# The mean square after the output projection from one summed tile, and the feed-forward's output in five PSUM banks

**Profiler page.** How to read it: one execution, slowest core, us unless ns; L and a number is a source line. 1 busy time by engine, 2 the same in 40 slices (tenths; PEclk the granted TensorE clock), 3 DMA queues, 4 the chain that set the end, 5 groups by cost and what they waited for, 6 DMA issues and landing times.

```text
span 296.8 us, 5702 instructions; the slowest of 8 cores (294.9 to 296.9 us)
## 1 busy us (share of the span) xinstructions
PE 273.1 (92%) x2166; PEld 228.8 (77%) x2166; DVE 127.4 (43%) x301; ACT 82.5 (28%) x119; POOL 10.5 (4%) x43
## 2 busy tenths in 40 slices
PE   0599899999989997999899999999999999999991
PEld 0366565465655676599799999999999899899991
DVE  2113365859278387668945321111111111211155
ACT  2246663022677667696114100000000000000011
POOL 2000000010101200000100000000000000000000
PEclk9999999999999999999999999999999999999998
DMA  6999999999999328999999999999999988920001
GB/s 162 313 330 312 346 335 337 322 333 318 330 349 336 115 60 254 285 299 317 341 328 348 345 342 336 346 342 339 336 326 299 282 265 220 282 75 3 0 2 75
DMA packets 12747, 79.25 MB, mean 267 GB/s; under 512 B 1440, under 2 KB 3632, under 8 KB 6704
## 3 DMA queue, kind: packets, MB, share of 16 engines
q1 hardware_dynamic: 12400, 78.51, 81.9%
q10 hardware_dynamic: 288, 0.35, 0.3%
q0 software_dynamic: 32, 0.02, 0.0%
HBM read 78.02 MB, written 0.85 MB: 266 GB/s over the span
## 4 chain that ended last, share of the span: by engine, by line
PE 67%; DVE 10%; DMA 6%; issue 5%; SPq 4%; ACT 4%; DVEq 1%; ACTq 0%
PE psum L629 20%; PE psum L645 20%; PE psum L429 10%; DMA ring<-scales 6%; PE psum L476 5%; PE psum L606 5%; PE psum L448 4%; DVE xc L975 3%; SPq L299 2%; SPq L305 2%; PE psum L516 1%; DVE row L945 1%; ACT xc L718 1%; DVE ig L1011 1%; ACT aa L747 1%
## 5 line engine op out<-in xcount | busy, mean ns | idle before, releaser
L629 PE MATMUL psum<-hf,ring 128*128 128x138 f32 x512 | 63.2, 280 | 0.0
L429 PE MATMUL psum<-hm,w_xr_sb 128*128 128x344 f32 x192 | 61.7, 469 | 1.5 <-DVEq L955 1.5
L629 PEld LDWEIGHTS psum<-hf,ring 128*128 128x128 f32 x512 | 61.5, 189 | 0.8 <-issue 0.8
L645 PE MATMUL psum<-hidden,ring 128*128 128x136 f32 x512 | 61.8, 279 | 0.0
L645 PEld LDWEIGHTS psum<-hidden,ring 128*128 128x128 f32 x512 | 60.4, 190 | 0.1
L429 PEld LDWEIGHTS psum<-hm,w_xr_sb 128*128 128x128 f32 x192 | 36.2, 194 | 21.9 <-issue 5.7
L1193 DVE TENSOR_TENSOR pre<-psum,rs 128x272 f32<-128x272 f32 x16 | 7.1, 442 | 81.9 <-PE psum L629 81.7
L838 ACT ACTIVATE sq_own<-x 128x408 f32<-128x408 f32 (+1 forms) x3 | 1.5, 506 | 120.0 <-DVE x L1053 120.0
L487 PE MATMUL psum<-hm,ring 128*128 128x138 f32 x192 | 23.2, 281 | 0.6 <-DVEq L983 0.6
L487 PEld LDWEIGHTS psum<-hm,ring 128*128 128x128 f32 x192 | 22.8, 189 | 1.2 <-issue 1.1
L448 PE MATMUL psum<-ring,silu 128*32 128x256 f32 x320 | 19.3, 382 | 0.0
(11 more groups left out here) (134 smaller groups left out, 203.5 us busy)
## 6 DMA issues: line engine op xcount, KB each, us to landing
ring<-pieces SPq DMA_DIRECT2D x32, 1024.0 KB, 15.2
ring<-pieces SPq DMA_DIRECT2D x15, 2048.0 KB, 16.2
xin<-x SPq DMA_DIRECT2D x8, 516.0 KB, 14.2
ring<-scales SPq DMA_DIRECT2D x8, 512.0 KB, 12.1
w_xr_sb<-w_xr SPq DMA_DIRECT2D x8, 256.0 KB, 19.4
x<-x SPq DMA_DIRECT2D x1, 544.0 KB, 16.5
y<-y_out SPq DMA_DIRECT2D x2, 272.0 KB, 2.5
gates_sb<-gates SPq DMA_DIRECT2D x1, 512.0 KB, 20.4
```

The costliest lines, as they stand in the source:

```text
L429: last = mm(bank[:, i, :], w_xr[:, k, P * j:P * j + P], hm[:, k, XG * i:XG * i + XG], start=k == 0, stop=k == KD - 1)
L629: last = mm(bank_at(6 + b % 2)[:, EXT * c:EXT * c + EXT], w[:, k, P * c:P * c + P], hf[:, k, :], start=k == 0 and (b > 0 or c == 0), stop= ...
L645: last = mm(out_tile(o), w[:, c, P * o:P * o + P], hidden[:, b % 2, c, :], start=b == 0 and c == 0 and o % 3 == 0, stop=final and c == 1, ...
```

**Old kernel.**

| what | value |
|---|---|
| time, median of 3 runs | 298.99 us (298.70 to 299.12) |
| the profiled execution: its own time | 298.38 us |
| the profiled execution: span of its slowest core | 296.9 us |
| busy over the span: TensorE, VectorE, ScalarE | 92%, 43%, 28% |
| TensorE busy from 172 to 200 us of the span | 28.00 of 28.00 us, granted clock 1.00, DMA share 1.00 |
| TensorE busy from 240 to 284 us | 44.00 of 44.00 us, granted clock 1.00, DMA share 0.36 |
| TensorE busy from 284 to 297 us | 6.39 of 13.00 us, granted clock 0.84, DMA share 0.11 |

**Reference program.**

```python
def rms_norm(x, g):
    return x * lax.rsqrt(jnp.mean(x * x, axis=-1, keepdims=True) + EPS) * g

x = x + gt_m * (merged @ w_out[l])
hf = rms_norm(x, g_ffn[l]) * (1.0 + sc_f) + sh_f
x = x + gt_f * (jnp.square(jax.nn.relu(hf @ w_ff1[l])) @ w_ff2[l])
...
y = rms_norm(x, g_final)
```

**Patch.** VectorE adds the eight tiles of squares to one in three additions (four tiles and four, two and two, one and one), and TensorE makes one product with the mean, once the last addition is done. The eight tiles of the feed-forward's output, before in three banks as 3, 3 and 2 (as those of the output projection still are), stand in five banks as 2, 2, 2, 1 and 1. VectorE waits for each bank's last tile before it reads the bank, and ScalarE's last squares are parts of 4, 3 and 1 tiles instead of 3, 3 and 2.

```diff
-          ("mix", (6,)), ("out", (3, 4, 5)), ("ss_sg", (1,)), ("ss_o", (2,)), ("y", (3, 4, 5)), ("gt_f", (1,)),
-          ("ss_y", (0,))]
+          ("mix", (6,)), ("out", (3, 4, 5)), ("ss_sg", (1,)), ("ss_o", (2,)), ("y", (3, 4, 5, 0, 1)), ("gt_f", (2,)),
+          ("ss_y", (2,))]
...
+OUT_AT = [(3 + o // 3, o % 3) for o in range(KD)]
+Y_AT = [(3, 0), (3, 1), (4, 0), (4, 1), (5, 0), (5, 1), (0, 0), (1, 0)]
+
+X2_PARTS = ((0, 4), (4, 7), (7, 8))
...
-                        last = mm(out_tile(o), w[:, c, P * o:P * o + P], hidden[:, b % 2, c, :],
-                                  start=b == 0 and c == 0 and o % 3 == 0, stop=final and c == 1, skip_group_check=True)
+                        last = mm(tile_at(Y_AT[o]), w[:, c, P * o:P * o + P], hidden[:, b % 2, c, :],
+                                  start=b == 0 and c == 0 and Y_AT[o][1] == 0, stop=final and c == 1, skip_group_check=True)
...
-            sum_own("ss_o", sq_own, KD, mean_x, {4 * i: (S["x1_sq"], i + 1) for i in range(2)})
+            sum_own("ss_o", sq_own, 1, mean_x, {0: (S["x1_sq"], 5)})
...
-            sum_own("ss_y", sq_own, KD, mean_x, {3 * i: (S["x2_sq"], i + 1) for i in range(3)})
+            sum_own("ss_y", sq_own, KD, mean_x, {k0: (S["x2_sq"], i + 1) for i, (k0, _) in enumerate(X2_PARTS)})
...
-            for i in range(3):
-                k1 = min(3 * i + 3, KD)
+            for k0, k1 in X2_PARTS:
                 act.wait_ge(S["x2_done"], k1)
-                s.activation(sq_own[:, 3 * i:k1, :], x1[:, 3 * i:k1, :], ACT.Square).then_inc(S["x2_sq"], 1)
+                s.activation(sq_own[:, k0:k1, :], x1[:, k0:k1, :], ACT.Square).then_inc(S["x2_sq"], 1)
...
+            for i, n in enumerate((4, 2, 1)):
+                dve.wait_ge(S["x1_sq"], i + 2)
+                v.tensor_tensor(sq_own[:, 0:n, :], sq_own[:, 0:n, :], sq_own[:, n:2 * n, :], ALU.add).then_inc(S["x1_sq"], 1)
             inverse("ss_o", N_O)
...
-                if o % 3 == 0:
-                    dve.wait_ge(S["y_full"], min(o + 3, KD))
+                if Y_AT[o][1] == 0:
+                    dve.wait_ge(S["y_full"], max(i for i in range(KD) if Y_AT[i][0] == Y_AT[o][0]) + 1)
                 residual("y", o, "gt_f", S["x2_done"])
```

More of the change, by code:

```diff
@@ L245, in build_program, with tile_at @@
         bank_at = lambda b: psum[:, 512 * b:512 * b + 512]
+        def tile_at(place):
+            bank, n = place
+            return bank_at(bank)[:, OWN * n:OWN * n + OWN]
         def three(name, n):
@@ L517, in sum_own @@
                 last.then_inc(full_of(use), 1)
-            def out_tile(i):
-                return bank_at(USE["out"][0] + i // 3)[:, OWN * (i % 3):OWN * (i % 3) + OWN]
             def inputs(j, *ks):
@@ L605, in _ @@
                             pe.wait_ge(S[name], k - k0 + 1)
-                        last = mm(out_tile(o), w[:, k, P * (o % 4):P * (o % 4) + P], merged[:, k, :],
+                        last = mm(tile_at(OUT_AT[o]), w[:, k, P * (o % 4):P * (o % 4) + P], merged[:, k, :],
                                   start=k == 0 and o % 3 == 0, stop=k == KD - 1, skip_group_check=True)
@@ L1048, in residual @@
             def residual(name, o, gate, done):
-                b = USE[name][0] + o // 3
-                src = psum[:, 512 * b + OWN * (o % 3):512 * b + OWN * (o % 3) + OWN]
+                src = tile_at((OUT_AT if name == "out" else Y_AT)[o])
                 for c, t0, t1 in PARTS:
```

**Effect.** Run time stayed within half a per cent, down by 0.35%.

| | before | after |
|---|---|---|
| time, median | 298.99 us (298.65 to 299.24, 5 runs) | 297.82 us (297.20 to 298.13, 5 runs) |
| the profiled execution: its own time, span of its slowest core | 298.38, 296.9 us | 297.23, 295.7 us |
| TensorE busy, and number of its matmul instructions | 273.1 us, 2166 | 271.9 us, 2152 |
| VectorE busy | 127.4 us | 128.7 us |

The ratio is 0.9965, with a 95% interval of 0.9949 to 0.9981: 1.17 us faster, and clear of no difference. 297.3 us was forecast, with a range of 296.8 to 298.0. Every time and ratio in this document leaves out one slow execution of the kernel with the banks and parts alone: it took 342.68 us, with granted clocks of 0.825 to 0.874 on cores 0 to 3, where the other cores had 0.99.

What follows compares the result with a forecast made beforehand. From 162 us to the last output tile gapless TensorE was taken as the bound, so matmuls removed there move the end: 298.99 - 1.3 (sum) - 0.4 (end) = 297.3 us, within 296.8 to 298.0.

Steps and rivals of the forecast that it cites:

- The matmuls and the wait: At the norm's sum: 14 of 16 matmuls leave TensorE's queue, 1.62 us, less 0.3 us waiting for VectorE: 1.3 us gained.
- the estimate for 136 columns: At the norm's sum: VectorE's last dependent addition, over 136 columns, was put at about 0.3 us.
- No new wait: After the norm's sum: first hidden block comes as far behind the sum as before, 3.5 us after next block's input starts.
- The end: VectorE's last residual add: four tiles left instead of five, 0.35 us, plus 0.05 us from smaller last squares: 0.4 us gained.
- the smaller last part: At the end: last squares shrink from 272 to 136 columns, one tile summed behind them instead of two; 0.05 us counted.
- The way to slower: TensorE's wait ahead of the one product lowers its granted clock: 2 us of work lost, 299.3 us; chance of slower 0.02.
- The main step: At the norm's sum: fewer matmuls in TensorE's queue, less the wait for VectorE's additions, gain 1.3 us.
- the two other steps: No new wait at the first hidden block, and a gain of 0.4 us at the kernel's end.

**Why the time fell by 1.2 us, and why 1.7 had been forecast.**

**The main cause is TensorE's queue at the norm's sum.** Before the change TensorE is busy for all of the 122 us from 162 to 284 us of the span, at granted clock 1.00, so what is taken out of its queue comes off the end. The long stretch behind the sum kept its length: from the first output product to the start of the last two output blocks it took 108.92 us before and 108.93 after. Fourteen of the sum's sixteen matmuls left the queue, 0.116 us each, 1.62 us. For this the product waited 0.29 us for VectorE's last addition, and the two matmuls that were left took 0.31 us from the first to the next block's first, where they take 0.23 without the wait. 1.62 - 0.29 - 0.08 = 1.25 us, which is what the second block moved forward. With the additions alone the kernel ran at 0.9968 of the time before (0.9955 to 0.9980), with the whole change at 0.9965 (0.9949 to 0.9981), and with the five banks and the new parts of squares alone at 1.0004 (0.9995 to 1.0013).

The forecast was 1.3 us at the sum and 0.4 us at the end, 1.7 in all. Its steps one by one:

**The matmuls and the wait: right, but the size of the wait in part by luck.** The forecast took 1.62 us for the matmuls and 0.3 for the wait, 1.3 us. Measured were 1.25. The three additions lasted from 164.83 to 166.51, 0.73, 0.44 and 0.30 us; the estimate for 136 columns, about 0.3, held. Ahead of each addition the forecast put 0.17 us, and the trace shows about 0.1, so that the last one ended 3.92 us behind the first block's first matmul instead of 4.09. But the product started only 0.14 us after that end, for which the forecast had nothing. The two errors cancel: the product started at 4.06. The 0.08 us that the two matmuls took longer from a standing start were not in the forecast either.

**"No new wait" at the first hidden block: wrong, by 0.20 us.** The first hidden block is the input of the first output product. The forecast said that the first output product would find its input as early as before and wait for nothing new. It looked at the data. The hidden block came as far behind the sum as before, and that was so: its last operation ends 3.51 us behind the second block's first matmul in both kernels. What it left out is what stands in TensorE's own queue between that wait and the first product. The output now lies in five banks, and the kernel waits, one instruction each, until the earlier contents of these banks are read: one such instruction became three. The trace shows them on the queue that loads the weights (the line of the wait is L235 before and L241 after). Before, over 171 to 172 us (duration ns as min/median/max, then first and last start):

```profile
L235 PEldq EVENT_SEMAPHORE  x1: 51/51/51, 171.6 to 171.6; - x1
```

After, over 170 to 171.2 us:

```profile
L241 PEldq EVENT_SEMAPHORE  x3: 51/51/51, 170.7 to 170.9; - x3
```

All had long been fulfilled (VectorE's last reading of these banks ended at 163.89, 6.8 us before), and each still took its turn, about 0.1 us from one to the next. They stood behind the wait on the hidden block, where the queue had run dry, so nothing hid them. With the three moved among the matmuls of the second block the product started 3.78 us after that block's start instead of 4.08, and the scaled output came 0.33 us earlier. With the five banks and the old sum of eight products the first output product also came at 4.09: the loss belongs to the banks and not to the shorter sum. The Trainium skill, in "Perfetto Trace Analysis", section "Identifying Dependency Chains", says that an instruction which waits on several engines may have EventSemaphore instructions with the further conditions put ahead of it. The rows above are such instructions ahead of the output product, here written by the kernel itself, and here they have a price.

**The end: 0.4 us forecast, 0.23 measured.** Two tiles to a bank instead of three let VectorE start the residual add 0.47 us earlier and end it 0.40 us earlier; 0.35 was forecast. The two more waits lengthened the add by 0.07 us, from 3.43 to 3.50, and not by 0.1. The step that failed is that this would pass through to the root whole, with 0.05 us more for the smaller last part. The chain does not run through the last tile of the residual. Before, it left VectorE after the sixth tile, with ScalarE's second part of squares and five tiles of products behind it. The change made the second part tiles five to seven, so it waited for the seventh tile instead: it started 8.11 us after the last two output blocks' first product, where the sixth tile had let it start at 8.12 before. The chain of waits of the changed kernel stays on TensorE at this place, because the ends of matmul rows are modelled and leave a gap of only 0.04 us. But the second eight products start at 288.77, 0.69 us behind the start of the second part at 288.08, the same distance as before (288.75 to 289.44), and their weight loads stood for 0.22 us ahead of them, so they waited for ScalarE here too. What was left as a gain is one tile of products less behind it, four instead of five, two matmuls or 0.23 us. With the five banks kept and the parts 3, 3 and 2 as before, the second part started at 7.72 and the root at 9.90, against 10.07 in the change and 10.30 before: the banks are worth 0.40 us at the end, and the new parts took 0.17 of that back.

**The way to slower did not come.** A wait of TensorE ahead of the product might have lowered its granted clock, which the forecast priced at 2 us, from an assumed 4 us at half clock that no row showed. Over 166.5 to 171 and 171 to 180 us of the changed kernel, with 0.30 us of standing in the weight loads just ahead of the product (at 166.62), the granted clock is 1.00, the full level of 2.4 GHz, and the second block lasts 3.94 us as before.

The sum of the steps, 1.25 - 0.20 + 0.23 = 1.28 us, lies within the interval of what was measured (0.57 to 1.52 us, from the ratio's interval). The main step was right and made the kernel faster by most of what was forecast. That 297.82 us fell inside the range of 296.8 to 298.0 does not save the two other steps: each was counted too well, by about 0.2 us, and the range was wide enough for both.

**What to carry to other kernels.**

Where one engine is busy without a gap, additions on an idle engine that spare it matmuls pay, and the price is the wait that they leave: here three additions bought 1.62 us of TensorE for 0.37. Waits that are sure to be fulfilled are not free where an engine stands dry: put them ahead of the last wait, among work that is already queued. When the pieces of a last stage are cut anew, ask which tile each piece now waits for, and follow the chain piece by piece; the last piece need not be on it.

**What the runs showed of the hardware that was not expected.**

- A fulfilled wait in TensorE's queue costs about 0.1 us each when it stands alone (51 ns in its row, about 0.1 us from one to the next): two more cost 0.20 us, three moved away gave back 0.30. Among queued matmuls three of them cost nothing that shows: the second block with the waits in its middle let the output product start after 3.78 us, and 32 matmuls take 3.77. The Trainium skill, in "Perfetto Trace Analysis", section "Tensor Engine Instruction (MATMUL, LD_WEIGHTS)", has the sequencer free for the next instruction once a matmul is pushed into the wait queue. The trace agrees: the last of the three moved waits was done at 167.3 us, about 2 us before the matmul that follows it in the program (the 25th of a block that starts at 166.56, so near 169.4, an estimate at 0.118 us each).
- Two matmuls of 136 columns from a standing start took 0.31 us to the next block's first matmul; in an unbroken stream they took 0.23.
- The kernel with the five banks and the new parts alone loses 0.20 us at one place and wins 0.23 us at another, almost 120 us later. Its time cannot be told from no change, 1.0004 (0.9995 to 1.0013); distances inside the trace, taken from a common instruction on the same core, agree within a few hundredths of a us and show both.
